# A hybrid decoder layer with the residual kept channel-major: stationary weight blocks in down and output products, square sums by a constant matrix

## The chip, the cores and the metric

The kernel runs on the 8 cores of one Trainium2 chip, the same program on each. The metric is the device time of the slowest core in microseconds (us). Times of single stretches come from one profiled execution, on its slowest core.

## What is computed

One layer over 2048 prompt tokens with 16 meta tokens ahead, and over short sequences of new tokens; all matrices have a model width of 1024. Cut to what matters:

```python
def rmsnorm(x, g):
    y = x * lax.rsqrt(jnp.mean(x * x, axis=-1, keepdims=True) + EPS)
    return y * g

def swiglu(x, wg, wu, wd):                     # wg, wu: 1024 x 2816, wd: 2816 x 1024
    return (jax.nn.silu(x @ wg) * (x @ wu)) @ wd

x = x + 0.5 * swiglu(rmsnorm(x, g1), w1g, w1u, w1d)
z = rmsnorm(x, gm) @ w_in + b_in               # 1536 columns: conv, gate, pool
u = z[..., :512] * jax.nn.sigmoid(z[..., 512:1024])
c = depthwise_causal_conv(u_ext, w_dw, b_dw)   # width 31
c = jax.nn.silu(layernorm(c, ln_g, ln_b))
q = multiscale_pool(p_ext, pos0, w_pool, pool_scale)
x = x + jnp.concatenate([c, q], axis=-1) @ w_out + b_out
x = x + 0.5 * swiglu(rmsnorm(x, g2), w2g, w2u, w2d)
y = rmsnorm(x, norm_final)                     # meta tokens dropped
```

The outputs are y and the last inputs of convolution and pooling.

## The kernel before

Each core takes one prompt sequence with its meta tokens (2064 tokens) and 16 of the short sequences of 4 tokens: 2128 tokens. They form two groups G of 1024 and 1104 tokens. Gate and up products work on token tiles (`TILES`): two of 512 in the first group, three of 368 in the second. There the weight blocks of 128 x 128 are stationary, the normalised activations move, channel-major in `xT` (channels on partitions, bf16), and one unit is eight products into `psg` (line 502) and eight into `psu` (line 507).

The residual is token-major: 17 blocks of 128 tokens (the last has 80) by 1024 channels, f32. It lies in DRAM as `xr` between phases and passes through six buffers `stg`. In the down product (line 540) the hidden columns of a block are stationary and 512 columns of the weights move: 22 products for each half of a block, into one of the two banks `psd`. The output product (line 582) is made likewise, with 8 products for a half. VectorE adds the residual (`residual`, line 974). ScalarE sums the squares of a row as it squares (`deviation`, line 738) and makes the root from logarithm and exponential (740, 742). VectorE multiplies by root and gain rows (`normalise`, 964), TensorE transposes the block in eight pieces into `pst` (`transpose`, 594), and ScalarE copies it to `xT` (`evacuate`, 771). The final norm is `finish` (1207). The output bias is added to `xr` in DRAM by accumulating transfers that POOL sends (`add_bias`, 1298).

The order of all work is written out by hand for each engine: start; gate and up of the first SwiGLU on group 0, its down phase, input product z, the same for group 1, output phase of group 0, second SwiGLU of group 0, output phase of group 1, second SwiGLU of group 1. The second output phase thus comes right after the down phase of group 0 in the second SwiGLU (the third down phase). Convolution taps (line 1008) and pooling on VectorE, and the LayerNorm on all three engines (`ln_copies`, `ln_stats`, `ln_var`, `ln_std`, `ln_scale`, `ln_shift`, `ln_out`: 795 to 820 and 1087 to 1107), are strewn into the phases beside it by step numbers (`beside_first`, `beside_second`, `ln_first`, `ln_second`). Each engine works off its list in order. Silu needs another function table on ScalarE than logarithm and exponential.

Queues: POOL sends the weights (f32 in DRAM, bf16 in a ring of 11 slots), each when its slot is free. SP sends the loads of x and part of the last stores, ScalarE the other stores. At the start SP sends two blocks of x, the gain rows `g1` (512 KB), then further blocks; POOL sends the first weights when the second block has landed, the second weights after the fifth, the rest after the eighth. A first run of small products (`warm`) fills TensorE's time until then.

## Time and profile before

| | us |
|---|---|
| median of 3 runs | 1175.55 |
| profiled execution, its own time | 1175.59 |
| its span on the slowest core | 1174.0 |
| spans of the eight cores | 1170.1 to 1174.0 |
| TensorE busy | 1151.2 (98%) |
| VectorE busy | 658.3 (56%) |
| ScalarE busy | 409.2 (35%) |

The span runs from the first to the last instruction; the time has 1.6 us around it. The mean granted clock of TensorE lies between 0.993 and 0.998 of full speed on the eight cores.

The profile is read by engines, by stretches (busy time of each engine between two times), by lines of the kernel (groups of like instructions: count, busy time, mean duration, idle time ahead and what ended it) and in order of time. Products overlap in their pipeline, so the distance between starts tells more than a duration.

### The profile page before, as it was taken

The numbers are of one execution on the slowest core, as the hardware profiler recorded it, in microseconds if no ns is written. First come the engines' busy times: TensorE is split into PE (matmuls) and PEld (weight loads), VectorE is DVE, ScalarE is ACT, GpSimd is POOL, SyncE is SP. The second block draws the span as 40 slices with busy tenths as digits, with TensorE's granted clock in tenths as the row PEclk, the third lists the DMA queues.
The fourth block names the chain that finished last, engine by engine and source line by source line (L and its number), as shares of the span: only waits on it lengthen the run. The fifth ranks groups of instructions, "written<-read, shape, count | busy, mean of one in ns | idle before, by whom it ended". The sixth has DMA issues, their size and how long they took to land.

```text
span 1174.0 us, 18745 instructions; the slowest of 8 cores (1170.1 to 1174.0 us)
## 1 busy us (share of the span) xinstructions
PE 1151.2 (98%) x6356; PEld 606.1 (52%) x6356; DVE 658.3 (56%) x769; ACT 409.2 (35%) x747; POOL 98.0 (8%) x176
## 2 busy tenths in 40 slices
PE   5999999999999999999999999999999999999997
PEld 4444444445566666444655444444444666666443
DVE  3133223542999999835377889999466322222222
ACT  6268511224313211243665313211476411111212
POOL 1100000010111110000100111111000100000000
PEclk8999999999999999999999999999999999999999
DMA  8999943259856564323996998666348994444231
GB/s 204 192 214 200 212 84 76 108 125 202 140 108 109 108 106 71 84 105 96 197 158 200 219 138 126 108 119 124 114 113 284 214 159 73 72 73 69 78 90 51
DMA packets 44474, 156.26 MB, mean 133 GB/s; under 512 B 5760, under 2 KB 6912, under 8 KB 44352
## 3 DMA queue, kind: packets, MB, share of 16 engines
q0 software_dynamic: 24848, 89.63, 46.6%
q1 hardware_dynamic: 13200, 43.55, 12.2%
q10 hardware_dynamic: 6336, 21.87, 4.8%
q8 instruction: 57, 0.93, 0.3%
q14 instruction: 33, 0.27, 0.1%
HBM read 209.50 MB, written 36.37 MB: 209 GB/s over the span
## 4 chain that ended last, share of the span: by engine, by line
PE 96%; DMA 2%; ACT 1%; issue 1%; SPq 0%; DVE 0%; ACTq 0%; DVEq 0%; POOLq 0%
PE psg L502 30%; PE psu L507 30%; PE psd L540 28%; PE psd L582 5%; PE pst L594 2%; DMA sb_stg<-xp 1%; DMA sb_w<-wgu 1%; ACT sb_xa L820 0%; PE psd L602 0%; PE psu L614 0%; PE psg L613 0%; PE psd L559 0%; ACT sb_xa L771 0%; DVE sb_stg L974 0%; SPq L1350 0%
## 5 line engine op out<-in xcount | busy, mean ns | idle before, releaser
L540 PE MATMUL psd<-sb_w,sb_h 128*128 128x512 bf16 (+1 forms) x1496 | 326.1, 379 | 0.0
L957 DVE TENSOR_TENSOR sb_h<-psu,sb_sg 128x368 bf16<-128x368 f32 (+1 forms) x220 | 131.7, 599 | 244.1 <-PE psu L507 226.6
L703 ACT ACTIVATE sb_sg<-psg 128x368 f32<-128x368 f32 (+1 forms) x220 | 115.6, 525 | 412.0 <-PE psg L502 389.1
L540 PEld LDWEIGHTS psd<-sb_w,sb_h 128*128 128x128 bf16 (+1 forms) x1496 | 147.6, 99 | 171.7
L502 PE MATMUL psg<-sb_xb,sb_w 128*128 128x368 bf16 x1200 | 211.5, 319 | 0.3 <-ACT sb_sg L712 0.3
L507 PE MATMUL psu<-sb_xb,sb_w 128*128 128x368 bf16 x1200 | 211.5, 319 | 0.0
L502 PE MATMUL psg<-sb_xa,sb_w 128*128 128x512 bf16 x800 | 190.3, 381 | 5.4 <-ACT sb_xa L771 3.0
L507 PE MATMUL psu<-sb_xa,sb_w 128*128 128x512 bf16 x800 | 189.4, 380 | 0.0
L738 ACT ACTIVATE sb_xn<-sb_stg 128x1024 bf16<-128x1024 f32 (+1 forms) x67 | 70.7, 1055 | 237.9 <-DVE sb_stg L974 231.6
L507 PEld LDWEIGHTS psu<-sb_xb,sb_w 128*128 128x128 bf16 x1200 | 117.4, 98 | 69.6
L502 PEld LDWEIGHTS psg<-sb_xb,sb_w 128*128 128x128 bf16 x1200 | 117.1, 98 | 70.3 <-issue 0.7
L974 DVE SCALAR_TENSOR_TENSOR sb_stg<-psd,sb_stg 128x512 f32<-128x512 f32 (+1 forms) x102 | 70.2, 690 | 139.5 <-PE psd L540 119.9
L1008 DVE SCALAR_TENSOR_TENSOR sb_xa<-sb_u,sb_consts,sb_xa 128x1024 f32<-128x1024 bf16 x104 | 129.1, 1277 | 0.0
L502 PEld LDWEIGHTS psg<-sb_xa,sb_w 128*128 128x128 bf16 x800 | 77.8, 98 | 96.4 <-issue 7.0
L507 PEld LDWEIGHTS psu<-sb_xa,sb_w 128*128 128x128 bf16 x800 | 78.5, 98 | 95.0 <-issue 1.1
L1008 DVE SCALAR_TENSOR_TENSOR sb_xb<-sb_u,sb_consts,sb_xb 128x1040 f32<-128x1040 bf16 x96 | 119.8, 1294 | 0.0
L1289 POOL DMA_DIRECT2D sb_w<-wgu x88 | 47.0, 541 | 600.4 <-PE psu L507 364.4
L964 DVE SCALAR_TENSOR_TENSOR sb_xn<-sb_stg,sb_rs,sb_gb 128x1024 bf16<-128x1024 f32 (+1 forms) x51 | 65.3, 1282 | 54.9 <-ACT sb_rs L742 52.1
L1289 POOL DMA_DIRECT2D sb_w<-wd x44 | 23.5, 534 | 289.8 <-PE psu L507 282.3
L1207 DVE SCALAR_TENSOR_TENSOR sb_stg<-sb_stg,sb_rs,sb_gb 128x1024 f32<-128x1024 f32 x16 | 20.5, 1284 | 29.3 <-ACT sb_rs L742 29.3
L594 PE MATMUL pst<-sb_ident,sb_xn 128*128 128x128 bf16 (+1 forms) x392 | 30.1, 221 | 6.6 <-DVE sb_xn L964 6.4
L594 PEld LDWEIGHTS pst<-sb_ident,sb_xn 128*128 128x128 bf16 (+1 forms) x392 | 26.0, 100 | 17.0 <-issue 7.3
(117 smaller groups left out, 565.1 us busy)
## 6 DMA issues: line engine op xcount, KB each, us to landing
sb_w<-wgu POOLq DMA_DIRECT2D x88, 512.0 KB, 14.9
sb_w<-wd POOLq DMA_DIRECT2D x44, 512.0 KB, 5.2
xr<-sb_stg ACTq DMA_DIRECT2D x32, 512.0 KB, 4.4
sb_stg<-xr SPq DMA_DIRECT2D x32, 512.0 KB, 5.3
sb_stg<-xp SPq DMA_DIRECT2D x30, 512.0 KB, 10.2
xr<-bout POOLq DMA_DIRECT2D x16, 512.0 KB, 8.8
sb_w<-win POOLq DMA_DIRECT2D x12, 512.0 KB, 16.9
yp<-sb_stg SPq DMA_DIRECT2D x8, 512.0 KB, 2.6
```

What stands on the lines that cost most here:

```text
L502: ins = e.matmul(psg[pair][:, 0:N], lhsT=gu_w(n, 0, kc), rhs=xT[G][:, kc, c0:c0 + N], start=(kc == 0), stop=(kc == KC - 1))
L507: ins = e.matmul(psu[pair][:, 0:N], lhsT=gu_w(n, 1, kc), rhs=xT[G][:, kc, c0:c0 + N], start=(kc == 0), stop=(kc == KC - 1))
L540: ins = e.matmul(psd[DNO[x] % 2][0:rows, :], lhsT=h[:, j, c0:c0 + rows], rhs=flat_w(n0, flat), start=(j == 0), stop=(j == JC - 1))
L582: ins = e.matmul(psd[DNO[x] % 2][0:rows, :], lhsT=lhs, rhs=w, start=(k == 0), stop=(k == KC - 1))
L594: ins = e.transpose(out=pst_of(v)[:, kc, 0:rows], in_=xn_t[n % NXN][0:rows, kc * 128:(kc + 1) * 128], identity=ident[0:rows, 0:rows])
L703: e.activation(out=dst[:, 0:N], in_=psg[UNIT_NO[u] % 2][:, 0:N], func=AF.Silu).then_inc(a_g.s, 1)
L738: e.activation(out=junk[0:rows, :], in_=stage(v)[0:rows, :], func=AF.Square, accum_out=ss[0:rows, n:n + 1]).then_inc(a_ss.s, 1)
L957: e.tensor_tensor(out=h[:, j, c0:c0 + N], in0=psu[UNIT_NO[u] % 2][:, 0:N], in1=sg_t[k][:, 0:N], op=ALU.mult).then_inc(v_un.s, 1)
L964: e.scalar_tensor_tensor(out=xn_t[XNO[v] % NXN][0:rows, :], in0=stage(v)[0:rows, :], scalar=rs[0:rows, n:n + 1], in1=gain[0:rows, :], op0= ...
L974: e.scalar_tensor_tensor(out=part, in0=psd[DNO[x] % 2][0:rows, :], scalar=scale, in1=part, op0=ALU.mult, op1=ALU.add).then_inc(v_x.s, 1)
L1008: ins = e.scalar_tensor_tensor(out=acc, in0=ubuf[:, c, k:k + Np], scalar=cc(C_WDW + c * CONV_W + k), in1=was, op0=ALU.mult, op1=ALU.add)
L1289: e.dma_start(out=ring[n % NW][:, :], in_=w_src(n), max_dma_last_dim=8192).then_inc(d_w[n % NW].s, 16)
```

## The change

The residual becomes channel-major, f32, in DRAM (`x0`, `xr`, `y`: eight rows of 128 channels by tokens) and on the chip. Its unit is a chunk: 128 channels of one token tile, in a ring of 15 buffers `xc`. The inputs are transposed and put together on the host, and the output is turned back there. Down and output products take weight blocks of 128 x 128 as stationary operand and move the tokens of a tile: a group of 22 or 8 products gives one chunk. In the last down phase the tiles are 448, 448 and 208 tokens wide (`LAST_TILES`); in the other ones as for gate and up.

The transposes, their copies, the gain rows, the identity and the accumulating bias transfers are gone. Gains and output bias are columns of the constants. The squares of a chunk are made by ScalarE in bf16; VectorE adds up squares of two to four chunks (`add_square`, grouped by `sums_of`), and TensorE multiplies each sum with a constant matrix (`norm_stats`), which puts the mean square of every token on all partitions. The root (`root`) is one logarithm and one exponential over a whole tile, and `normalise` is one pass per chunk. The steps of the LayerNorm have new places.

```diff
-BLOCKS = (tuple(range(0, 8)), tuple(range(8, 17)))
+LAST_TILES = ((0, 448), (448, 448), (896, 208))
-NSTG = 6
+NX = 15
+NACC = 4
+NSQ = 3
-LN_AT = (4, 3)
+LN_AT = ({11: 0, 14: 1}, {9: 0, 11: 1, 13: 2})
+def sums_of(kind, G, t):
+    if (kind, G, t) == ("n1", 0, 0):
+        return tuple((d,) for d in range(KC))
+    if kind == "n1" and G == 1:
+        return ((0, 1, 2, 3), (4, 5, 6, 7))
+    if kind == "d1" or (kind, G) == ("d2", 1):
+        return ((0, 1, 2, 3), (4, 5, 6), (7,))
+    return ((0, 1), (2, 3), (4, 5, 6), (7,))
```

On TensorE (sums, down product, output phase):

```diff
+            def norm_stats(v, g0=0, g1=KC):
...
+                for g in range(g0, min(g1, len(sums))):
+                    ch = (*v, sums[g][-1])
+                    if begins_sum(ch):
+                        e.wait_ge(a_sq.s, a_sq.at(ch))
+                    else:
+                        e.wait_ge(v_add.s, v_add.at(ch))
+                    e.matmul(bank[:, 0:n], lhsT=ones_ln[:, :], rhs=acc_of(ch)[:, 0:n], start=(g == 0), stop=(g == len(sums) - 1)).then_inc(pe_s.s, 1)
...
-                    ins = e.matmul(psd[DNO[x] % 2][0:rows, :], lhsT=h[:, j, c0:c0 + rows], rhs=flat_w(n0, flat), start=(j == 0), stop=(j == JC - 1))
+                    ins = e.matmul(psd[DNO[x] % 2][:, 0:N], lhsT=flat_w(n0, flat), rhs=h[:, j, c0:c0 + N], start=(j == 0), stop=(j == JC - 1))
...
+            def out_phase(G):
+                for _, _, t, d in chunks("out", G):
+                    out(G, t, d)
+                    if t and d == 1:
+                        norm_stats(("out", G, t - 1))
+                    if G == 1 and t == 0 and d == 0:
+                        norm_stats(("d2", 0, 1))
```

On ScalarE:

```diff
+            def square(ch):
...
+                e.activation(out=square_of(ch), in_=xs(ch), func=AF.Square).then_inc(a_sq.s, 1)
+                if ch[0] in ("d1", "out"):
+                    store(e, ch)
+            def root(v):
...
+                e.activation(out=rr[:, 0:n], in_=pss[VNO[v] % 2][:, 0:n], func=AF.Ln, scale=CC / D, bias=epsc[:, 0:1]).then_inc(a_lg.s, 1)
+                e.activation(out=rr[:, 0:n], in_=rr[:, 0:n], func=AF.Exp, scale=-0.5).then_inc(a_rs.s, 1)
+            def ln_second(n):
+                if n == 8:
                     ln_copies(1, 0)
...
+                elif n == 14:
                     ln_std(1, 2)
                     ln_out(1, 1)
...
+            def out_phase(G):
+                for ch in chunks("out", G):
+                    _, _, t, d = ch
+                    square(ch)
+                    if t and d == 1:
+                        root(("out", G, t - 1))
+                    if G == 1 and t == 0:
+                        if d == 0:
+                            root(("d2", 0, 1))
+                            ln_out(1, 2)
+                        if 2 <= d < 6:
+                            for i in (2 * d - 4, 2 * d - 3):
+                                store_y(e, ("d2", 0, 1, i))
```

On VectorE:

```diff
+            def normalise(ch):
...
+                e.scalar_tensor_tensor(out=dst, in0=xs(ch), scalar=cc(gain + d), in1=rr[:, 0:N], op0=ALU.mult, op1=ALU.mult).then_inc(v_xn.s, 1)
+            def residual(ch, x):
+                e.wait_ge(*x_landed(ch))
+                e.wait_ge(pe_d.s, pe_d.at(x))
+                if ch[0] == "out":
+                    e.scalar_tensor_tensor(out=xs(ch), in0=psd[DNO[x] % 2][:, 0:N], scalar=cc(C_BO + ch[3]), in1=xs(ch), op0=ALU.add, op1=ALU.add).then_inc(v_x.s, 1)
+                else:
+                    e.scalar_tensor_tensor(out=xs(ch), in0=psd[DNO[x] % 2][:, 0:N], scalar=0.5, in1=xs(ch), op0=ALU.mult, op1=ALU.add).then_inc(v_x.s, 1)
+            def add_square(ch):
+                if begins_sum(ch):
+                    return
...
+                e.tensor_tensor(out=x, in0=x, in1=square_of(ch), op=ALU.add).then_inc(v_add.s, 1)
...
             def beside_second(n):
                 if n < 8:
                     conv(3 - n % 2 if n < 7 else len(pending["conv"]))
...
+                elif n == 14:
                     ln_shift(1, 1)
                     ln_var(1, 2)
+                elif n == 15:
                     ln_prod(1, 2)
                     ln_scale(1, 2)
...
             def out_phase(G):
...
+                for n, ch in enumerate(seq):
+                    if n:
+                        add_square(seq[n - 1])
+                    residual(ch, ("o", G, t, d))
+                    if t and 2 <= d < 6:
+                        normalise(("out", G, t - 1, 2 * d - 4))
+                        normalise(("out", G, t - 1, 2 * d - 3))
+                    if G == 0 and n % 4 == 1:
+                        conv(1)
+                    if G == 1 and t == 0:
+                        if d == 0:
+                            ln_shift(1, 2)
+                        if 1 <= d < 5:
+                            normalise(("d2", 0, 1, 2 * d - 2))
+                            normalise(("d2", 0, 1, 2 * d - 1))
```

On SP and on POOL:

```diff
+            def load(ch):
...
+                if n >= NX:
+                    was = CHUNKS[n - NX]
+                    e.wait_ge(v_xn.s, v_xn.at(was))
+                    if stored(was):
+                        e.wait_ge(*store_landed(was))
...
-            e.wait_ge(*x_landed(("n1", 1)))
+            e.wait_ge(*x_landed(("n1", 0, 0, 3)))
             cast_load()
-            e.wait_ge(*x_landed(("n1", 4)))
+            e.wait_ge(*x_landed(("n1", 0, 1, 1)))
             cast_load()
-            e.wait_ge(*x_landed(("n1", 7)))
+            e.wait_ge(*x_landed(("n1", 0, 1, 7)))
             cast_load(NW - 2)
```

## Rows read from the trace of the kernel before

**Rows 1.** The page, engines: busy us (share of the span) and instructions.

```profile
PE 1151.2 (98%) x6356; PEld 606.1 (52%) x6356; DVE 658.3 (56%) x769; ACT 409.2 (35%) x747; POOL 98.0 (8%) x176
```

**Rows 2.** Stretches: from:to, length, busy us of each engine, granted clock, DMA share, GB/s.

```profile
0.00:20.10 20.10, 11.88 (x128) 11.13 (x129) 5.79 (x10) 11.91 (x23) 1.19 (x6) 0.83 0.87 227
20.10:36.48 16.38, 10.86 (x64) 5.40 (x65) 5.83 (x5) 12.11 (x23) 6.27 (x12) 0.90 0.83 153
36.48:880.40 843.92, 843.10 (x4497) 428.71 (x4498) 560.74 (x629) 306.89 (x542) 74.69 (x129) 1.00 0.67 136
880.40:916.00 35.60, 34.22 (x198) 17.05 (x195) 22.39 (x27) 24.42 (x48) 3.36 (x7) 1.00 0.84 269
916.00:1167.20 251.20, 251.15 (x1475) 143.79 (x1472) 61.71 (x96) 51.90 (x110) 12.54 (x24) 1.00 0.47 95
```

**Rows 3.** Order of time, TensorE: start, us until the last ends, line, count.

```profile
244.15 0.61 PE L594 MATMUL pst<-sb_ident,sb_xn 128*128 128x128 bf16 x8
244.60 14.41 PE L540 MATMUL psd<-sb_w,sb_h 128*128 128x512 bf16 x66
258.84 0.61 PE L594 MATMUL pst<-sb_ident,sb_xn 128*128 128x128 bf16 x8
...
924.44 1.41 PE L502 MATMUL psg<-sb_xb,sb_w 128*128 128x368 bf16 x8
...
939.40 1.41 PE L502 MATMUL psg<-sb_xb,sb_w 128*128 128x368 bf16 x8
```

**Rows 4.** Lines, TensorE: count, busy us and mean ns, idle before.

```profile
L540 PE MATMUL psd<-sb_w,sb_h 128*128 128x512 bf16 (+1 forms) x1496 | 326.1, 379 | 0.0
L594 PE MATMUL pst<-sb_ident,sb_xn 128*128 128x128 bf16 (+1 forms) x392 | 30.1, 221 | 6.6 <-DVE sb_xn L964 6.4
```

**Rows 5.** Lines by shape, VectorE: residual, convolution tap, 368-column pass, LayerNorm shift.

```profile
L974 DVE SCALAR_TENSOR_TENSOR sb_stg<-psd,sb_stg 128x512 f32<-128x512 f32 x96 | 66.1, 690 | 129.1 <-PE psd L540 110.9 <-PE psd L582 18.1
L1008 DVE SCALAR_TENSOR_TENSOR sb_xb<-sb_u,sb_consts,sb_xb 128x1040 f32<-128x1040 bf16 x96 | 119.8, 1294 | 0.0
L983 DVE SCALAR_TENSOR_TENSOR sb_u<-sb_sg 128x368 bf16<-128x368 f32 x8 | 4.3, 541 | 9.6 <-ACT sb_sg L714 9.6
L1107 DVE TENSOR_TENSOR sb_xb<-sb_xb,sb_sg 128x1472 f32<-128x1472 f32 x3 | 5.0, 1682 | 0.0
```

**Rows 6.** Order of time, ScalarE: a table load and four LayerNorm outputs of 368 columns.

```profile
871.54 1.28 ACT L820 ACT_TABLE_LOAD   x1
872.83 0.69 ACT L820 ACTIVATE sb_xb<-sb_xb,sb_consts 128x368 bf16<-128x368 f32 x1
...
873.43 1.85 ACT L820 ACTIVATE sb_xb<-sb_xb,sb_consts 128x368 bf16<-128x368 f32 x3
```

**Rows 7.** Lines by shape, ScalarE: squares of 368 and of 512 columns.

```profile
L796 ACT ACTIVATE sb_csq<-sb_xb 128x368 bf16<-128x368 f32 x6 | 3.0, 497 | 0.0
L796 ACT ACTIVATE sb_csq<-sb_xa 128x512 bf16<-128x512 f32 x4 | 2.5, 621 | 0.0
```

**Rows 8.** Order of time, start and tail: [idle before, releaser].

```profile
12.60 1.06 ACT L738 ACTIVATE sb_xn<-sb_stg 128x1024 bf16<-128x1024 f32 x1 [0.97 <-DMA sb_stg<-xp]
...
20.11 1.89 PE L502 MATMUL psg<-sb_xa,sb_w 128*128 128x512 bf16 x8 [1.07 <-ACT sb_xa L771]
...
28.34 3.18 PE L502 MATMUL psg<-sb_xa,sb_w 128*128 128x512 bf16 x8 [2.42 <-DMA sb_w<-wgu]
...
36.48 1.89 PE L502 MATMUL psg<-sb_xa,sb_w 128*128 128x512 bf16 x8 [1.94 <-ACT sb_xa L771]
...
1171.05 0.62 ACTq L469 DMA_DIRECT2D ys<-sb_gb  x1
```

**Rows 9.** The page, DMA issues: count, KB each, median us from issue to landing.

```profile
sb_stg<-xr SPq DMA_DIRECT2D x32, 512.0 KB, 5.3
sb_stg<-xp SPq DMA_DIRECT2D x30, 512.0 KB, 10.2
...
yp<-sb_stg SPq DMA_DIRECT2D x8, 512.0 KB, 2.6
```

More of the change, by code:

```diff
@@ L143, in down_seq, with out_seq @@
 def down_seq(f, G):
-    return [("d", f, b, i) for b, i in halves(G)]
+    return [("d", f, G, t, d) for _, _, t, d in chunks(f"d{f + 1}", G)]
+def out_seq(G):
+    return [("o", G, t, d) for _, _, t, d in chunks("out", G)]
 def ln_group(f, G):
@@ L483, in free_pair, with unit @@
                 return (a_g.s, a_g.at(was)), (v_un.s, v_un.at(was))
-            def unit(u, w):
+            def unit(u, w, between=None):
                 kind, G, j, t = u
@@ L1261, in _ @@
             for i, (j, t) in enumerate(gu_order(1, 0)):
+                if i in (0, 1, 2):
+                    for d in range(3 * i, min(KC, 3 * i + 3)):
+                        normalise(("out", 0, 1, d))
                 hidden(1, 0, j, t)
+                if i < 2:
+                    continue
                 if i in (2, 5, 8, 11):
```

783 lines of the change are left out of this document (310 added, 473 removed).

## The prediction

> **What bounds the kernel now.** Read the engine shares first: TensorE is busy for 1151.2 of 1174.0 us, VectorE for 56% [rows 1]. Then the table of stretches: from 36.48 to 880.40 TensorE lacks 0.8 us of the stretch, in the second output phase 1.4 (34.22 of 35.60), after it nothing until its last product at about 1167.15 [rows 2]. So a change pays by the TensorE time that it removes, and costs by the waits that it puts into stretches that have none. Another 13.7 us lie open in the first 36.5 (11.88 busy of 20.10, then 10.86 of 16.38) [rows 2], and 6.85 in the tail.
>
> **What a product costs.** The listed duration of a matmul is no price, since products overlap; the distance between starts is. 66 products of 512 columns lie between 244.60 and 258.84: 0.2158 each. 96 of 368 lie between 924.44 and 939.40: 0.1558 each. Eight transposes of 128 columns take from 244.15 to 244.60: 0.45 [rows 3]. A line through the first two is 0.417 ns a column and 2.2 ns a product; at 128 columns it gives 0.445 for eight, the third distance. I use it for the widths that before does not have: 448 columns 0.189, 208 columns 0.089.
>
> **The change on TensorE, part by part.** (1) Transposes: 51 blocks of eight. The first eight blocks lie in the start, which is costed by itself; 43 x 0.445 = 19.1, less 0.5 for the three blocks of 80 rows: **-18.6**. (2) Down products: before 1496 of 512 columns [rows 4], the 80-row blocks too, as the width is that of the moving weights: 323.0. After, tokens move: 704 of 512 (152.0), 528 of 368 (82.3), 352 of 448 (66.6), 176 of 208 (15.7): 316.6, **-6.4**. (3) Output products: 272 of 512, 58.7; after 128 of 512 and 192 of 368: 57.5, **-1.2**. (4) Square sums by the constant matrix, outside start and tail: 22 of 512, 27 of 368, 6 of 448: 4.7 + 4.2 + 1.1 = **+10.0**. TensorE's own sum: **-16.2**.
>
> **What is taken at nothing.** Residuals, squares, pair sums and normalisations of the down phases: a group lasts 22 x 0.2158 = 4.75 (512) or 3.43 (368) and covers them. VectorE's hardest step of 512 columns is a residual of 0.69, three convolution taps of 1.29 and a pair sum [rows 5]: 4.6 plus the sum. At 368 columns it is 0.54, two taps 2.58 and a sum. No row shows a bf16 pair sum; the nearest are the passes of 0.69 and 0.54, its upper end, and below lies nothing. I take half, 0.3. At the upper end seven steps run 0.2 over, 1.6 us in all. The Trainium skill, page "VectorE: DVE Perf Modes" (section on Mode 2x_1P), lets a packed 16-bit tensor_tensor give two results a cycle at 0.96 GHz; an estimate from that is 0.27 us for 512 columns, and no run here shows it. Whole tiles wait for one root now, but at the gate products three to five units of other work lie between: nothing. The 17 bias transfers of POOL become a column operand of the residual; POOL's queue gets shorter, but TensorE waits for no weight after 28.34: nothing. SP sends 160 chunk loads instead of 68 blocks through 15 buffers, each behind the normalisation and the store of the buffer's last user: nothing in the down phases, where at least four groups (13.7 us) lie between, against 5.3 to landing [rows 9].
>
> **What is not covered: the second output phase.** Its groups last only 8 x 0.1558 = 1.25, and the last LayerNorm tile, the root of the down output and its normalisation are queued there. Let 0 be the end of the last down group. VectorE has the third tile's variance after the group before: -4.75 + 0.1 + residual 0.69 + shift 1.68 + 0.54 = -1.74 [rows 5]. ScalarE then does a table load and two passes (1.28 + 1.0), a second load and four outputs of the second tile (1.28 + 2.5), and only then the square of the last down chunk (0.62) [rows 6, 7]: 4.96. TensorE has made the first output group (1.25) and three of four square sums (0.65) and stands from 1.9 to 5.0: **3.1**. Group two ends at 6.5. ScalarE goes on: square 0.5, load and root 2.5, load and four outputs of the third tile 3.8; it has the square of group two at 12.3. VectorE works in order: the pair sum of groups one and two stands ahead of the third residual, so that one ends at 13.2. Two PSUM banks let TensorE make groups three and four by 9; group five starts at 13.2: another **4.3**. Then VectorE's queue sets the pace (residual 0.54, two normalisations of 0.69, a sum every other time): group eight ends at 20.3, where 10.9 would do: **+9.4** in all. The two later tiles lose 0.5 each to the same pace, and the wait of 1.4 of before goes [rows 2]: **+9.0**. The ends: 3.1 - 1.4 = +1.7 if the queues catch up after the first wait, +16 if every late step repeats in the later tiles. I take the worked chain. In the first output phase groups last 1.73 and the same queue is just covered: +0.5 at its end. In the third down phase the first LayerNorm copies now follow a root: +0.75.
>
> **The table switches.** The load takes 1.28 and the output starts at once (871.54, 872.83) [rows 6]. The Trainium skill, page "ScalarE: Activation LUTs" (What ACT_TABLE_LOAD costs), adds a drain, 2.66 us a switch; the row has no such gap, and by the page the four switches of the chain would add 5.5, 1176 in all.
>
> **Start and tail.** The third 512 KB block landed by 12.60, with the gain rows ahead of it in SP's queue [rows 8]; the new first tile is as many bytes, in eight chunks. From 12.6: square 0.62, sum 0.43, two root passes 1.2, first normalisation 0.69: 15.6; eight normalisations, 0.6 apart, pace the first gate group to 20.5, against 22.0 [rows 8]. The second unit waited for weights until 28.34, the third for its columns until 36.48. The weights are now asked for some two us earlier, with 512 KB less ahead of them; but the second tile's root needs all eight chunks, table loads stand on both sides of it, and its normalisations pace that group to about 39, against 38.2. I take **+1**, between -4 and +4. Tail: the last store is issued by 1171.7 and the span ends at 1174.0, so 2.3 to land [rows 8]. After: residual, square, sum and two root passes of 208 columns, about 0.37 each with hand-offs: 2.0; eight normalisations 2.2; issue 0.4; landing 2.3: 6.9, against 6.85: **0**, give or take 1.
>
> **Sum.** -16.2 + 9.0 + 0.5 + 0.75 + 1 + 0 = -4.9. The profiled execution has a span of 1174.0 and a time of 1175.6, 1.6 around the span, and the median of the runs is the same (1175.55). 1175.6 - 4.9 = **1171**.
>
> **Rivals.**
> (a) The queues of the second output phase catch up and the start shrinks: -16.2 + 1.7 + 0.5, -2 at the start: 1160; 1156 if the first wait goes too and the start saves 4. For it: VectorE is busy for 56% only [rows 1]. Against: the order in the queues is fixed. Chance 0.28.
> (b) The chunk ring becomes late. The eighth output chunk reuses a buffer that is normalised at about 9, stored behind the third square at 14.2 and landed 2.6 later; a load of 5.3 lands at 22.1, where VectorE wants it at 20 [rows 9]: +2. It decides once a load takes over 3.2. If each takes the 10.2 that x took under load [rows 9], the eighth chunk of each of three tiles costs 5 more: +17, 1188, slower than before. For it: this phase moves 269 GB/s [rows 2]. Against: the bias traffic is gone and the chunks are smaller. Chance 0.14.
> (c) A table switch holds ScalarE for twice its row: 1.28 more for each of four in the chain, 1176. Against it stands the row. Chance 0.03. This is what the Trainium skill's page on ScalarE, named above, would make of the kernel.
> (d) TensorE's clock falls. In the first 20.1 us it was busy for 59% and the granted clock was 0.83; after the wait for weights eight products took 3.18 instead of 1.73, near the lower level of 1.2 GHz [rows 2, 8]. If both output phases run at that level, 24 x 1.25 + 16 x 1.73 = 58 us become 116, of which some 18 lie in waits already counted: +40, 1211. [...] Chance 0.05.
> (e) The removed transposes were hidden: excluded, they stand back to back with products [rows 3].
>
> **How the numbers follow.** The worked chain holds 0.5, (a) 0.28, (b) 0.14, (c) 0.03, (d) 0.05. The likeliest gives 1171, by itself 1164 to 1180. The range goes down to (a)'s end, 1156, and up to (b)'s, 1188. A difference of 2% (1152 or 1199) is about what a measurement of this kernel can tell from no change. Faster than that needs more than (a)'s best end: 0.06, taken from (a). Slower needs (d), or more late chunks than (b) prices: 0.08. Within: 0.86.
>
> **What would show it.** Right: the transposes' lines gone, down starts 0.2158 and 0.1558 apart, the gate stretches unchanged, and the second output phase with 9 to 10 us of idle TensorE, first for ScalarE's square of the last down chunk, then for the third residual; its first tile lasts about 20 us. Wrong: idle before down groups (VectorE or loads too late), a granted clock below 0.9 after 40 us, residuals released by loads (b), a steady gate stretch that begins past 40 us.

## The result, and the profile after

The changed kernel takes 1200.4 us (median of 4 runs, 1199.9 to 1200.8) against 1175.3: a ratio of 1.0214, 95% interval 1.0194 to 1.0234. It is slower; whether by 2% or more is open, as the interval spans 1.02. Runs in a slower state of the chip, in which one die shows a lower granted clock, are left out of all times here. The prediction was 1171, range 1156 to 1188. The profiled execution spans 1199.0 us on its slowest core (core 6), 25.0 more than before, and TensorE is the engine to look at again. The engines' line of the page, as [rows 1]:

```profile
PE 1148.4 (96%) x6330; PEld 616.8 (51%) x6330; DVE 695.2 (58%) x965; ACT 346.1 (29%) x611; POOL 82.5 (7%) x159
```

TensorE's busy time hardly fell, and it now stands still for 50.6 us instead of 22.8. The table of stretches of the changed kernel, cut where its own stages begin, with the columns of [rows 2]:

```profile
0.00:20.10 20.10, 11.26 (x106) 9.27 (x107) 5.50 (x13) 7.83 (x13) 0.86 (x5) 0.94 0.82 180
20.10:49.00 28.90, 19.95 (x53) 6.40 (x52) 8.86 (x15) 11.48 (x16) 6.55 (x12) 0.69 1.01 173
49.00:884.25 835.25, 829.74 (x4375) 426.68 (x4374) 576.10 (x737) 249.99 (x439) 62.94 (x119) 1.00 0.61 122
884.25:941.05 56.80, 37.98 (x206) 19.89 (x205) 33.80 (x62) 25.44 (x43) 0.53 (x1) 0.91 0.86 235
941.05:1191.00 249.95, 249.09 (x1598) 154.49 (x1595) 67.72 (x131) 50.20 (x99) 11.63 (x22) 1.00 0.38 80
```

The same table of the kernel before, between the same events (three gate units done; the second output phase's first product; the first gate product behind it), to 0.15 us (the phase runs from 880.27 to 916.22, so it lasts 35.95):

```profile
39.94:880.40 840.46, 839.64 (x4482) 427.14 (x4481) 560.05 (x628) 306.15 (x540) 74.69 (x129) 1.00 0.67 136
880.40:916.20 35.80, 34.42 (x201) 17.25 (x199) 22.55 (x28) 24.51 (x48) 3.56 (x7) 1.00 0.84 268
```

So the 25 us are: start +9.1 (49.00 against 39.94); the dense stretch -5.2 (835.25 against 840.46: 9.9 less work, 4.7 more waits); the second output phase **+21.0** (56.80 against 35.80); the last stretch, 941.05 to 1191.00, 249.95 against 250.95 (916.20 to 1167.15), -1.0; the tail 8.0 against 6.85, +1.2.

The start, TensorE and then POOL in order of time, to be held against [rows 8]:

```profile
19.67 3.57 PE L472 MATMUL psg<-sb_xa,sb_w 128*128 128x512 bf16 x8 [5.91 <-DMA sb_w<-wgu]
29.14 3.57 PE L472 MATMUL psg<-sb_xa,sb_w 128*128 128x512 bf16 x8 [3.51 <-DMA sb_w<-wgu]
41.19 0.38 PE L472 MATMUL psg<-sb_xa,sb_w 128*128 128x512 bf16 x1 [3.84 <-DVE sb_xa L904]
41.85 4.56 PE L472 MATMUL psg<-sb_xa,sb_w 128*128 128x512 bf16 x7 [0.28 <-DVE sb_xa L904]
...
10.26 0.66 POOL L1246 DMA_DIRECT2D sb_w<-wgu  x1 [9.56 <-DMA sb_xc<-x]
22.01 0.53 POOL L1246 DMA_DIRECT2D sb_w<-wgu  x1 [11.09 <-DMA sb_xc<-x]
```

The second unit gets its weight at 29.14, and the third waits until 41.19 for normalised columns; each runs slowly after its wait: 23.03 - 19.67 is 0.42 a product in the first, twice the 0.2158 of [rows 3], so the lower of the clock's two levels, 1.2 GHz (granted mean 0.69 in the stretch).

The second output phase, TensorE's four longest waits, and VectorE's wait behind the last of them:

```profile
889.43 0.38 PE L498 MATMUL pss<-sb_acc,sb_ones_ln 128*128 128x512 bf16 x1 [3.12 <-ACT sb_acc L697]
897.92 1.08 PE L565 MATMUL psd<-sb_xb,sb_xa 128*128 128x368 bf16 x4 [4.04 <-DVE sb_xc L912]
904.17 0.78 PE L565 MATMUL psd<-sb_xb,sb_xa 128*128 128x368 bf16 x4 [1.66 <-DVE sb_xc L912]
914.69 1.39 PE L565 MATMUL psd<-sb_xb,sb_xa 128*128 128x368 bf16 x4 [5.38 <-DVE sb_xc L912]
...
913.94 0.60 DVE L912 SCALAR_TENSOR_TENSOR sb_xc<-psd,sb_consts,sb_xc 128x368 f32<-128x368 f32 x1 [5.01 <-DMA sb_xc<-xr]
```

The first two are the waits of the predicted chain (3.1 and 4.3 there). The last is a residual load that came late, the eighth of the first tile. What runs beside the loads shows in POOL's rows, first of the changed kernel (first and last of eleven weight transfers), then of the kernel before:

```profile
844.56 0.53 POOL L1246 DMA_DIRECT2D sb_w<-wgu  x1 [38.79 <-PE psd L526]
...
884.95 0.53 POOL L1246 DMA_DIRECT2D sb_w<-wgu  x1 [2.92 <-PE psd L526]
```

```profile
869.32 0.53 POOL L1289 DMA_DIRECT2D sb_w<-wgu  x1 [0.33 <-issue]
912.64 4.24 POOL L1289 DMA_DIRECT2D sb_w<-wgu  x8 [42.79 <-PE psd L582]
```

Before, three gate weights are asked for and the other eight wait until the second-last output block is done (the description of the queues above, by which each weight goes when its slot is free, leaves this wait out). The diff dropped it with the bias transfers around it, so all eleven are now asked for by 885 and run on beside the residual loads and stores. The views of transfers between 880 and 900, changed kernel and then before; q0 is POOL's queue, with packets, MB and its share of the 16 engines' time:

```profile
q0 software_dynamic: 626, 2.27, 66.9%
...
sb_xc<-xr SPq DMA_DIRECT2D x4, 184.0 KB, 13.3
xr<-sb_xc ACTq DMA_DIRECT2D x3, 184.0 KB, 9.4
```

```profile
q0 software_dynamic: 64, 0.20, 4.9%
...
sb_stg<-xr SPq DMA_DIRECT2D x5, 512.0 KB, 6.0
xr<-sb_stg ACTq DMA_DIRECT2D x4, 512.0 KB, 5.6
```

A chunk of a little over a third of the bytes takes twice as long to land. The eighth load itself stands in the changed kernel's chain of work that ended last (start, us, what), behind the store of its buffer's last user:

```profile
898.35 7.86 DMA y<-sb_xc
906.32 7.47 DMA sb_xc<-xr
913.94 0.61 DVE sb_xc L912
```

### The profile page after: what moved, and what is told of

The parts are those of the page before. It is cut to its first block, busy times and chain, and to the rows that moved or that the text cites. A ratio compares the mean times of both kernels' runs of the same rounds, so it can differ in the third digit from the quotient of the medians.

```text
span 1199.0 us, 18904 instructions; the slowest of 8 cores (1186.5 to 1199.0 us)
## 1 busy us (share of the span) xinstructions
PE 1148.4 (96%) x6330; PEld 616.8 (51%) x6330; DVE 695.2 (58%) x965; ACT 346.1 (29%) x611; POOL 82.5 (7%) x159
## 4 chain that ended last, share of the span: by engine, by line
PE 87%; DMA 3%; ACT 3%; DVE 3%; issue 2%; SPq 0%; ACTq 0%; DVEq 0%; POOLq 0%
PE psu L479 30%; PE psg L472 30%; PE psd L526 24%; PE psd L565 2%; DMA sb_xc<-x 1%; DVE sb_xc L912 1%; DMA y<-sb_xc 1%; DVE sb_xb L904 1%; PE pss L498 1%; DMA sb_xc<-xr 1%; DMA sb_w<-wgu 1%; ACT L707 1%; ACT sb_rr L707 0%; DVE sb_xa L904 0%; ACT sb_xa L758 0%
## 5 line engine op out<-in xcount | busy, mean ns | idle before, releaser
L526 PE MATMUL psd<-sb_h,sb_w 128*128 128x512 bf16 (+3 forms) x1760 | 319.3, 343 | 0.4 <-DVE sb_xc L914 0.3
L526 PEld LDWEIGHTS psd<-sb_h,sb_w 128*128 128x128 bf16 x1760 | 170.6, 98 | 146.9 <-issue 1.1
L472 PE MATMUL psg<-sb_xa,sb_w 128*128 128x512 bf16 x800 | 194.9, 386 | 14.0 <-DMA sb_w<-wgu 9.4
L479 PE MATMUL psu<-sb_xa,sb_w 128*128 128x512 bf16 x800 | 191.8, 383 | 0.0
L914 DVE SCALAR_TENSOR_TENSOR sb_xc<-psd,sb_xc 128x512 f32<-128x512 f32 (+3 forms) x80 | 48.1, 601 | 133.7 <-PE psd L526 133.6
L697 ACT ACTIVATE sb_sq<-sb_xc 128x368 bf16<-128x368 f32 (+3 forms) x90 | 49.2, 547 | 160.0 <-DVE sb_xc L914 135.9
L697 ACT ACTIVATE sb_acc<-sb_xc 128x512 bf16<-128x512 f32 (+3 forms) x70 | 39.5, 565 | 138.6 <-DVE sb_xc L914 92.8
L926 DVE TENSOR_TENSOR sb_acc<-sb_acc,sb_sq 128x368 bf16<-128x368 bf16 (+3 forms) x90 | 33.3, 370 | 31.9 <-ACT sb_sq L697 31.8
L904 DVE SCALAR_TENSOR_TENSOR sb_xa<-sb_xc,sb_consts,sb_rr 128x512 bf16<-128x512 f32 x48 | 32.9, 743 | 18.4 <-ACT sb_rr L709 18.4
L904 DVE SCALAR_TENSOR_TENSOR sb_xb<-sb_xc,sb_consts,sb_rr 128x368 bf16<-128x368 f32 x72 | 40.4, 593 | 5.4 <-ACT sb_rr L709 5.4
## 6 DMA issues: line engine op xcount, KB each, us to landing
sb_xc<-xr SPq DMA_DIRECT2D x32, 256.0 KB, 20.7
```

Source lines behind the costliest of these rows:

```text
L472: ins = e.matmul(psg[pair][:, 0:N], lhsT=gu_w(n, 0, kc), rhs=xT[G][:, kc, c0:c0 + N], start=(kc == 0), stop=(kc == KC - 1))
L479: ins = e.matmul(psu[pair][:, 0:N], lhsT=gu_w(n, 1, kc), rhs=xT[G][:, kc, c0:c0 + N], start=(kc == 0), stop=(kc == KC - 1))
L526: ins = e.matmul(psd[DNO[x] % 2][:, 0:N], lhsT=flat_w(n0, flat), rhs=h[:, j, c0:c0 + N], start=(j == 0), stop=(j == JC - 1))
L697: e.activation(out=square_of(ch), in_=xs(ch), func=AF.Square).then_inc(a_sq.s, 1)
L904: e.scalar_tensor_tensor(out=dst, in0=xs(ch), scalar=cc(gain + d), in1=rr[:, 0:N], op0=ALU.mult, op1=ALU.mult).then_inc(v_xn.s, 1)
L914: e.scalar_tensor_tensor(out=xs(ch), in0=psd[DNO[x] % 2][:, 0:N], scalar=0.5, in1=xs(ch), op0=ALU.mult, op1=ALU.add).then_inc(v_x.s, 1)
```

## The experiments

Times are medians; "phase" is the second output phase in the profile, from its first product to the first gate product. An execution's start differs by 2 to 3 us from one to the next, so a phase says more of the phase than the whole does. The kernel before was run again beside each group of experiments and took 1175.3 to 1176.4; each ratio is to its own group's.

| kernel | us | phase |
|---|---|---|
| before | 1175.3 | 35.95 |
| changed | 1200.4 | 56.8 |
| e1: wait back | 1195.1 | 51.3 |
| e2: queue order | 1200.3 | 54.0 |
| e3: e1 + e2 | 1190.9 | 46.9 |
| e4: start order | 1193.0 | 56.1 |
| e5: products in the waits | 1198.8 | 55.2 |
| e6: e3 + e4 | 1187.0 | 45.5 |
| e7: before without the wait | 1192.8 | 50.4 |
| e8: e6 + 4 outputs aside | 1187.4 | 45.7 |
| e9: e6 + spread passes | 1187.3 | 45.5 |
| e10: e9 + third tile earlier | 1185.6 | 44.7 |
| e11: e12 + outputs in the down groups | 1182.2 | 47.0 |
| e12: e10 + states late | 1182.5 | 47.5 |
| e13: e11 + 8 outputs aside | 1181.6 | 46.1 |
| e14: e13 without the wait | 1185.5 | 52.6 |
| e15: e11 + 17 chunk buffers | **1172.7** | **36.8** |
| e16: changed + wait + 17 buffers | 1195.0 | 48.3 |

The phase is that of each execution's slowest core. The medians over the eight cores of the same executions are 35.95 before (up to 36.0), 53.9 for the changed kernel (49.3 to 56.8), 49.4 for e1, 54.5 for e2, 45.6 for e3, 49.8 for e7, 36.75 for e15 (36.7 to 36.9) and 48.5 for e16 (48.3 to 49.2). Where no load is late the cores agree to a microsecond; in the changed kernel they spread over 7.5.

**e1, the wait back; e7, the wait taken from before.**

```diff
+            cast_until(("wd", 1, 0, 2))
+            e.wait_ge(pe_d.s, pe_d.at(out_seq(1)[-2]))
             cast_load(len(WEIGHTS))
```

> The changed kernel with one wait put back that the change took from POOL's queue: the last eight gate weights are asked for only once the seventh-last output group of the second output phase is done, as before. Theory T (transfers): in the changed kernel eleven weight transfers are issued between 844.56 and 884.95 beside the residual loads, which then take 13 to 21 us to land; with the wait back they land in 4 to 7 us, the waits of VectorE for loads (9.7 us in five) fall under 2 us, the second output phase shrinks from 56.8 to about 45 (what the chain of the prediction gave), and the whole to about 1189. Theory Q (queues): the loads are late because the normalisations and stores before them are late in ScalarE's and VectorE's queues; then the 5.0 us wait for a load stays, the phase stays at 55 or more and the whole at 1198 to 1200.

Measured: 1195.1, ratio to before 1.0160 (1.0145 to 1.0176); the group waited for is the second-last. Loads land in 4.0 us again (19 of them between 850 and 920), yet one wait of 2.79 for a load stays and the phase is 51.3: 5.5 less, half of what was expected (4.5 less on the median core). e7 takes the one wait out of the kernel before:

```diff
-            e.wait_ge(pe_d.s, pe_d.at(("o", BLOCKS[1][-2], 1)))
             cast_load(len(WEIGHTS))
```

> The kernel before with POOL's wait ahead of the last gate weights taken out and nothing else: one part of the change alone. Theory T (transfers): the eight weight transfers that began at 912.64 begin from about 870 and lie beside the residual loads and stores of the second output phase, which already move 269 GB/s; loads of 5.5 us take 10 or more, the phase of 35.95 grows by 4 to 12, the whole to 1180 to 1187. Rival: the row-major blocks of 4 KB rows and the ring of six have room, the phase grows by less than 1.5 and the whole stays at 1175 to 1177.

Measured: 1192.8, ratio 1.0140 (1.0125 to 1.0155). Its phase in the table of stretches, and its transfers between 860 and 930:

```profile
883.30:933.80 50.50, 38.40 (x202) 18.25 (x201) 22.31 (x28) 24.67 (x48) 0.93 (x2) 0.93 1.02 239
```

```profile
sb_stg<-xr SPq DMA_DIRECT2D x7, 512.0 KB, 12.4
xr<-sb_stg ACTq DMA_DIRECT2D x7, 512.0 KB, 20.3
```

One line of the diff, alone, costs 17 us, 14.5 of them in this phase (50.42 against 35.95; 13.9 on the median core). The profiled execution's start, which the edit does not touch, was 3.1 later (883.33 against 880.27). In the changed kernel the line costs less, 5.2 by e1; that other waits cover part of it there is argued, not shown.

**e2, queue order; e3, both.** ScalarE's outputs of LayerNorm tiles two and three go from down group 14 and from behind the root to behind the third and sixth output square.

```diff
-                    ln_out(1, 1)
...
-                            ln_out(1, 2)
+                        if d == 2:
+                            ln_out(1, 1)
+                        if d == 5:
+                            ln_out(1, 2)
```

> The changed kernel with ScalarE's order in the second output phase changed: the outputs of the second and third LayerNorm tile move from ahead of the square of the last down chunk and from behind the root to behind the third and the sixth output square of the first tile, which also saves a table load; POOL's queue stays as it is in the changed kernel. Theory Q (queues): the waits of 3.12 for the square and 4.04 for the third residual go, the normalisations and the stores come some 5 us earlier and with them the load that was 5.0 us late: the second output phase falls from 56.8 to 44 to 47, the whole to about 1189. Theory T (transfers): the first wait goes, but the second load lands at 891.7 whatever the queues do and later ones follow it; the phase keeps at least two waits for loads of together 8 us or more and lasts 52 to 56, the whole 1196 to 1200.

> Both changes to the second output phase in one kernel: the wait back in POOL's queue, and the outputs of the two late LayerNorm tiles behind the third and the sixth output square. Alone they took 5 us (the phase 51) and 3 us (the phase 53.4) off. If the late transfers and the queue order are all there is, the phase is near its products, 38 to 40, and the whole 1182 to 1184. Theory R (ring): the buffer of the eighth output chunk of a tile is the one of the down chunk that is normalised only in this tile, so its load cannot land in time however early the queues are; then a wait for a load of 2 to 4 us stays in the first tile and one of 1 to 3 in the second, the phase is 43 to 47 and the whole 1187 to 1190.

Measured: e2 takes 1199.4 and 1201.3: no gain. The waits of 3.12 and 4.04 are gone, but VectorE still waits 9.2 us for five loads (9.7 for five in the changed kernel), and the phase of the median core is no shorter (54.5 against 53.9): theory T. With transfers and order both mended (e3) the whole falls by 9.5 and the phase to 46.9. A load is still 2.12 late, but it is the second tile's second chunk: the phase is in theory R's range, the whole 0.9 above it, and the late chunk is another than it named.

**e4, start order; e6.**

```diff
-                if (j, t) == (1, 0):
+                if (j, t) == (0, 0):
                     norm_stats(("n1", 0, 1))
```

and the last four squares, their sums, the root and the normalisations likewise.

> The changed kernel with the order of the start changed: the last four squares of the second tile, their sums and its root come right behind the first gate group instead of behind the second, and its normalisations ahead of the second group's product on VectorE. Nothing of the transfers is changed. Theory O (order): the third gate group waits at 41.19 because the root stands behind the second group, which waits for its weights until 29.14; with the new order it begins at 34 to 36, steady work some 5 us earlier than 49.0, the whole at about 1195. Theory B (bytes): the second tile's columns and the second weight share one stream of transfers that is full to 0.93, so the weights and the last chunks come later or as late; the gain is under 2 us, the whole 1198.5 to 1200.5.

> The wait back in POOL's queue, the new order in the second output phase and the new order of the start together. If the start's 6 to 7 us and the phase's gain add up, the whole is that of the kernel without the new start less 6.5: 1181 to 1183 by theory R, 1176 without it. If the start's gain is eaten by the later phases, no more than 3 less.

Measured: e4 1193.0, ratio 1.0145 (1.0128 to 1.0162): 7.4 less, theory O. The third unit begins at 36.3 instead of 41.19, and steady work at 41.20. In e6 3.9 of that remained, less than either sum expected: TensorE waited 3.82 at 120 for a silu behind a square whose chunk had not landed.

**e5, products in the waits.**

```diff
+                        norm_stats(("d2", 0, 1), 0, 2)
+                        warm(50)
+                        norm_stats(("d2", 0, 1), 2)
...
+                    if G == 1 and t == 0 and d == 3:
+                        warm(64)
+                    if G == 1 and (t, d) == (1, 0):
+                        warm(84)
```

> The changed kernel with 50, 64 and 84 products of 128 columns with the constant matrix, whose results nobody reads, put into TensorE's three long waits of the second output phase (at about 56 ns each they last 2.8, 3.6 and 4.7 us, less than the waits of 3.12, 4.04 and 5.38). Theory C (clock): the granted clock falls because TensorE stands still; kept busy it stays at 1.0, output groups stay at 1.25 instead of up to 2.5 us, TensorE's own work in the phase falls by about 6 us and the phase by 3 to 6: the whole 1194 to 1197. Against C: the queues and loads set the pace behind each wait anyway, so faster groups only wait longer and the whole stays within 1.5 us of 1200.4.

Measured: 1198.8; the clock stays at 0.97 in the phase (0.91 without), the phase is 1.6 shorter, the whole 1.6. The slow clock follows the waits, but is mostly hidden by what comes behind them: theory C's clock, not its gain. With loads never late no run prices it.

**e8, e9, e10: VectorE's load and the ring.** e8 lets four normalised chunks leave the ring; e9 spreads the normalisations (and takes the third LayerNorm tile one group earlier); e10 moves one tile of the start and the sums of two gate units as well.

```diff
# e8
-                dst = xs(ch) if kind == "d2" else xT[G][:, d, c0:c0 + N]
+                dst = xT[G][:, d, c0:c0 + N] if kind != "d2" else sg_t[d][:, 0:N] if aside(ch) else xs(ch)
# e9
-                        if 1 <= d < 5:
-                            normalise(("d2", 0, 1, 2 * d - 2))
-                            normalise(("d2", 0, 1, 2 * d - 1))
+                        if d:
+                            normalise(("d2", 0, 1, d - 1))
# e10
-                gate_up(1, 0, j, t, ("out", 0, 1) if n == 0 else None)
+                gate_up(1, 0, j, t)
+                if n == 0:
+                    norm_stats(("out", 0, 1))
```

> As the kernel with all three changes, and the normalised output of the first four chunks of the last down tile is written to the four LayerNorm scratch tiles instead of in place, so that their residual buffers come free at the normalisation and not at the landing of its store. Theory R (ring): the wait for the eighth load of the first tile goes, the phase shortens by 2 to 5 to 39 to 43, the whole to 1176 to 1179. If the load itself is what is late (the transfers share one limit of about 300 GB/s), the phase shortens by less than 1.

> As the kernel with the wait back, the new queue order and the new start (second output phase 45.5, whole 1187), with VectorE's work of that phase spread: the third LayerNorm tile's passes are done in the last three down groups, and the normalisations come one behind each residual instead of two behind four of them. Theory V (VectorE's pace): two normalisations of 0.70, a residual of 0.52 and a sum of 0.3 make 2.2 a step where a group lasts 1.25, and two LayerNorm passes of 1.69 stand ahead; spread, a step is 1.5, the waits for residuals (10.6 us) fall to 3 to 5, the phase lasts 37 to 40, the whole 1179 to 1181. Rival (transfers): a tile of the phase loads and stores 3 MB and the transfers move no more than 300 GB/s, so the loads set the pace once VectorE does not: waits for loads appear, the phase stays at 42 or more and the whole at 1184 or more.

> As the kernel with the spread passes, and two more: the squares, root and normalisations of the third tile of the start come one weight pair earlier, so that the load that waits for its buffer has 7 us more (with the new start it held a square and with it TensorE for 3.8 us at 120), and the last square sums of both output phases stand behind the first gate unit instead of inside it (waits of 0.85 to 1.9 us). Expected: 5 us less than the kernel with the spread passes alone, 1174 to 1176, which is the time of the kernel before, as the removed 16 us of TensorE are then set against about 3 us at the start, 2 to 4 in the second output phase beyond its products, 2 to 3 of waits in between and 1 in the tail. If the start's loads are late for another reason, 1178 or more.

Measured: e8 1187.4, e9 1187.3, e10 1185.6, phases 45.7, 45.5, 44.7. Neither VectorE's pace nor four places of the ring alone is what holds the phase; theory V fell, and the signs of e9's rival came: waits for loads of 3.2 us, where e6 has none. e10 was to save 5 us and saved 1.7; its wait in the start stayed too. Its square, in ScalarE's order of time, and the transfers between 60 and 110:

```profile
120.06 0.51 ACT L701 ACTIVATE sb_acc<-sb_xc 128x368 bf16<-128x368 f32 x1 [9.98 <-DMA sb_xc<-x]
```

```profile
sb_xc<-x SPq DMA_DIRECT2D x7, 184.0 KB, 24.5
ncs_old<-sconv SPq DMA_DIRECT2D x1, 832.0 KB, 43.2
```

**e12, states late; e11, ScalarE's outputs in the down groups.** e11 also takes the residual ahead of the pair sum.

```diff
# e11
-                    if n:
-                        add_square(seq[n - 1])
                     residual(ch, ("o", G, t, d))
+                    if n:
+                        add_square(seq[n - 1])
# e12, and in e11 too
-                if ch == ("n1", 1, 1, 3):
+                if ch == ("n1", 1, 2, 7):
                     e.dma_start(out=invc[:, :], ...
```

> As the kernel with all changes so far (whole 1185.6), with only SyncE's four transfers of the states moved behind the loads of the start. Theory S: the chunk load that took 40.7 us lands in under 20, the wait of TensorE for ScalarE of 3.2 us at 121 goes, the whole 1182 to 1183. If the load waits for the weights' transfers, the wait stays and the whole is 1185 to 1186.

> As the kernel with all changes so far (second output phase 44.7 with waits of 10, whole 1185.6), with four more: the outputs of the second and third LayerNorm tile are made inside the last two down groups; VectorE takes each residual before the pair sum of the chunk before, so that a late square no longer holds it; the normalisations start three groups later, and four of their outputs go to scratch tiles; SyncE's four transfers of the states come behind the loads of the start. Theory A (ScalarE's outputs): in the kernel with the spread passes the wait of 3.13 at the fifth group comes from the table load and four outputs ahead of a square, whose sum stands ahead of a residual; it goes, and the phase lasts 36 to 39. Theory S (SyncE's queue): the load that took 40.7 us in the start lies behind the state transfers in one queue; with these behind it the wait of 3.2 at 121 goes. Both right: 1174 to 1177. Only S: 1181 to 1183. Only A: 1178 to 1180. Neither (the transfers themselves set the pace): 1185.

Measured: e12 1182.5, 3.0 less than e10: theory S. The same seven chunk loads now land in

```profile
sb_xc<-x SPq DMA_DIRECT2D x7, 184.0 KB, 6.5
```

and the wait at 121 is gone. e11 gave nothing more in the whole (1182.2), and theory A fell: the phase is 47.0. Its first tile loses only 4.4 us to waits, but in the second TensorE waits 6.97 for a residual whose load VectorE awaited for 5.60. A delay removed ahead of a late load made the wait for it longer.

**e13, e14: no buffer waits for a store.**

```diff
-                dst = xs(ch) if kind == "d2" else xT[G][:, d, c0:c0 + N]
+                dst = xT[G][:, d, c0:c0 + N] if kind != "d2" else h32[:, d * 512:d * 512 + N] if aside(ch) else xs(ch)
```

> As the kernel with ScalarE's outputs moved and SyncE's state transfers late (phase 47.0, one wait of 6.97 for a load, whole 1182.2), but all eight normalised chunks of the last down tile go to the free hidden buffer, so that no residual buffer of the phase waits for a store. Theory R (ring): the load that was 5.6 us late waited for the normalisation, the store and its landing of a chunk normalised one tile earlier; the wait goes, the phase lasts 38 to 41, and the whole is 1174 to 1177. Theory S (rate): loads and stores of the phase move near their limit of about 300 GB/s; another load is late by as much, the phase stays at 45 or more and the whole at 1181 or more.

> The same kernel without POOL's wait ahead of the last gate weights, as the change left it. Theory T (transfers): eleven weight transfers beside the residual loads still cost; loads take 10 us and more, the phase grows by 5 to 15 us, the whole by as much, to 1180 to 1190. If the dropped wait only hurt because the ring or the queues were late too, the whole is within 2 us of the kernel with the wait.

Measured: e13 1181.6 and 46.1; e14 1185.5 and 52.6: the dropped wait still costs 3.8, and 6.5 in the phase. e13's time and phase are those of its theory S, but its first ten microseconds speak against a limit by rate. The first thirty microseconds in the table of stretches:

```profile
876.20:886.20 10.00, 7.43 (x45) 4.20 (x43) 5.49 (x9) 9.50 (x16) 0.00 (x0) 1.00 0.10 38
886.20:896.20 10.00, 8.16 (x49) 4.52 (x50) 9.14 (x18) 3.06 (x6) 0.00 (x0) 1.00 0.85 247
896.20:906.20 10.00, 7.88 (x50) 4.40 (x49) 6.94 (x14) 4.03 (x8) 0.00 (x0) 1.00 1.08 273
```

Transfers are nearly idle for ten microseconds (share 0.10), then full (1.08), and TensorE waits. The buffers of the next tile come free only at the normalisations, so its 1.5 MB of loads meet the stores.

**e15, 17 more buffers; e16, these without the queue order.** e15 also gives up the four outputs aside of e11 and takes the last down tile's root and normalisations one group later.

```diff
+INH = [ch for ch in CHUNKS if ch[:2] == ("out", 1)][7:]
...
+            if ch in INH:
+                c = JC * HMAX // 2 - (len(INH) - INH.index(ch)) * 368
+                return h32[:, c:c + 368]
```

> As the kernel with ScalarE's outputs moved and SyncE's state transfers late, and the last 17 of the 24 residual chunks of the second output phase are loaded into the hidden buffer, free since the last down product, all at the phase's start, instead of into ring buffers as these come free; the root of the last down tile comes one group later, behind the second output square. Theory R (ring): the loads were held back; 3.1 MB land in the first 11 us, when the transfers stood idle before, no residual waits for a load, the phase lasts 36 to 39 and the whole is 1171 to 1175, below the kernel before. Theory S (rate): the bytes of the phase need their time wherever they start; the stores and loads stay in one another's way, waits for loads of 4 us and more remain, the phase stays at 43 or more and the whole at 1179 or more.

> The changed kernel with late loads taken away only: POOL's wait ahead of the last gate weights put back, and the last 17 residual chunks of the second output phase loaded into the hidden buffer at the phase's start. ScalarE's and VectorE's order is that of the changed kernel, and so is the start. If the prediction's chain prices the queues rightly, no residual waits for a load, the waits of 3.1 and 4.0 to 4.4 stay, and the phase lasts 44 to 46 (predicted 45.0), the whole 1188 to 1190. If the queues cost more than the chain says, the phase stays at 48 or more and the whole at 1192 or more; if the two long waits came from late loads too, they go, and the phase is under 42.

Measured: e15 takes 1172.7, ratio **0.9973** (0.9960 to 0.9986), 0.3% below the kernel before. Its phase:

```profile
875.90:888.00 12.10, 10.02 (x62) 5.50 (x60) 8.17 (x14) 10.33 (x18) 0.00 (x0) 1.00 0.82 229
888.00:900.00 12.00, 10.49 (x65) 6.08 (x66) 11.08 (x22) 5.15 (x10) 0.00 (x0) 1.00 1.07 353
900.00:912.70 12.70, 12.62 (x82) 7.75 (x81) 11.33 (x25) 5.93 (x12) 0.52 (x1) 1.00 0.98 272
```

The transfers are busy at once, TensorE lacks 3.7 us of 36.8, and the clock stays at 1.00: theory R, on all eight cores (36.7 to 36.9). It moves 353 GB/s for 12 us, so the limit of about 300 GB/s that the rivals of e8, e9 and e13 weigh is not there. e16 has the early loads with the changed kernel's queues: no residual waits for a load, and the phase is 48.3. Its three tiles (eight groups each):

```profile
885.30:906.00 20.70, 14.50 (x69) 7.53 (x67) 13.95 (x22) 14.10 (x22) 0.00 (x0) 0.84 0.82 279
906.00:920.10 14.10, 11.36 (x69) 6.29 (x68) 9.80 (x21) 6.34 (x11) 0.00 (x0) 1.00 0.63 212
920.10:933.60 13.50, 11.42 (x70) 6.39 (x69) 9.75 (x21) 5.05 (x10) 0.53 (x1) 1.00 0.70 215
```

So of the 20.9 us by which the slowest core's phase grew, 12.4 remain when no load is late (48.3 - 35.95), and late loads add 8.5 (56.8 - 48.3). On the median core they add 5.4 (53.9 - 48.5), which is what the whole lost by them (1200.4 - 1195.0). On top of e1's wait the early loads give nothing in the whole (1195.0 against 1195.1) and 0.9 in the median phase; they pay only with the queues reordered as well (e15).

## Why the prediction was wrong

By stretch, the prediction's terms are +1 at the start, -10.5 in the dense stretch, +6.8 in the second output phase, -2.2 in the last stretch and 0 in the tail; measured were +9.1, -5.2, +21.0, -1.0 and +1.2. Nearly half of the miss is the second output phase, over a quarter the start.

**TensorE's own sum** (-16.2). In the dense stretch the prediction's terms come to -11.8 (34 blocks of transposes -14.8, the second down phase -3.2, square sums +6.2), and the busy time fell by 9.9. The last down phase, 1107.41 to 1191.00, takes 83.6, where the terms give 66.6 + 15.7 + 1.1 = 83.4. So this step was right to about two microseconds.

**What was taken at nothing.** The down phases held: one wait of 0.34 for a residual in 49.00 to 884.25, none for a load. The pair sum of 512 columns takes 0.42, where 0.3 was taken (30 of them, 421 ns each). Nothing hung on it. The Trainium skill, page "VectorE: DVE Perf Modes" (Mode 2x_1P), has a packed 16-bit tensor_tensor give two results a cycle, which led to the estimate of 0.27 us at 0.96 GHz. The trace agrees with that rate: passes of 208, 368 and 512 columns take 0.262, 0.343 and 0.421, so a column adds 0.52 ns; some 0.15 us a pass are fixed, which the estimate left out. The sentence that failed is the one on POOL: "POOL's queue gets shorter, but TensorE waits for no weight after 28.34: nothing". It asked who waits for the weights, and not what waits behind them. Eight transfers moved from 912.64 and later to between 858 and 885, and ran on into a phase that already moved 269 GB/s.

**The second output phase** (+9.0, measured +20.9). The +9.0 are waits alone; TensorE's own work there falls by 2.2 (seven blocks of transposes -3.1, output products -1.2, square sums +2.1), so the chain's phase lasts 42.6, and not 45 as the expectations of e1 and e16 have it. The chain's first two waits came as worked out, 3.12 and 4.04 for 3.1 and 4.3 (in e16, without late loads, the second is 2.70). With loads never late (e16) the phase is 48.3, 5.7 more than the chain's. Its first tile takes 20.7 for 20.3, by luck: TensorE stands still for 6.2 where the chain has 9.4, but its work takes 14.5 instead of 10.8, as part of it ran at the lower clock (0.84 granted), which the chain left out. The two later tiles, taken to lose 0.5 each and so to last 11.1, last 14.1 and 13.5: in each, normalisations that wait for the root (1.46 and 0.91 on VectorE) stand ahead of a residual that TensorE needs. So the term that was mis-sized with loads in time is that of the later tiles.

The other 8.5 are **rival (b)**, chance 0.14: the wait for the eighth load of the first tile is there, 5.01. The store ahead of that load was sent 14.1 into the phase, for 14.2 in the rival; but it took 7.9 to land where 2.6 was taken, and the load 7.5 where 5.3 was. Both prices were medians of the whole run before [rows 9], not of a stretch with eight more weight transfers in it. **Rival (d)**, the clock, is there as a follower of the waits; with late loads e5 prices it at 1.6. **Rival (c)** fell: the table loads keep their 1.283 (11 of one line), and at 889.94 and 892.66 the next activation begins 0.02 after the load. The Trainium skill's page "ScalarE: Activation LUTs" (What ACT_TABLE_LOAD costs) adds a drain of some 1.38 us, which no switch here shows.

**The start** (+1, measured +9.1). The first tile was normalised when worked out (first normalisation ends at 15.9, predicted 15.6), but its gate group ended at 23.0 and not at 20.5: its weight landed at 19.67, and its products took 0.42 each. The step that cost most is the second tile: its normalisations were placed by their own pace, and the squares ahead of the root stand in ScalarE's queue behind the silu of the second unit, which waits for a weight until 29.14. POOL asks for that weight at 22.01, 2.2 later than the 19.78 of before, where two microseconds earlier was assumed; the first weight is asked for at 10.26, as before (10.32). e4 took 7.4 back by order alone.

**First output phase and gate units** (+0.5, measured 4.7 of waits in the dense stretch). In the phase it is 0.99 and 0.43; the 0.86 and 1.06 for square sums inside the first gate unit behind it had no term. In e10, where the sums stand behind the unit, one of 0.36 is left. The third down phase shows two waits of 0.33 at its LayerNorm copies, where +0.75 was taken. **Tail**: +1.2, just over the 1 allowed: the first normalisation starts 2.55 after the last down product, for 2.0, and the eight take 2.85, for 2.2.

With the start's order, the loads and the queues mended, e15 stands at 1172.7. The work removed from TensorE is real (9.9 us in the dense stretch), but the change as made handed back all of it and 25 us more.

## What to carry to other kernels

When a diff removes a wait, ask what was queued behind it and where those transfers will now fall; holding a prefetch back can save more than having the data early does. When a stretch has several late things one behind another (a queue's order, a load, a buffer), mending one moves the wait to the next: the queues' order alone (e2) gave nothing, POOL's wait alone (e1) 5.2, both (e3) 9.5, and only with buffers as well did the stretch come near its products. A change that shortens the bounding engine's work pays only where the buffers and queues of the shortest groups have the slack that the old layout gave them.

## What the runs showed of the hardware

Transfers of three queues slow one another: in the kernel before, 512 KB residual loads took 6.0 us with the weights held (880 to 900), and 12.4 with them released (e7, 860 to 930). This agrees with the Trainium skill, page "DMA: Bandwidth & Descriptors" (Issuing engines are not separate DMA queues), which has the queues of all issuing engines run on the same sixteen engines.

What the rows of 1472 bytes, which 368 columns make, cost in rate is open. In e13 the stretch with share 1.08 moved 273 GB/s, 253 per full share. Before, with rows of 4 KB, the two queues of the residual had 84% of 28 us for 8.0 MB, 340 per full share:

```profile
q1 hardware_dynamic: 1063, 3.83, 43.9%
q10 hardware_dynamic: 1146, 4.18, 40.3%
```

(the view of transfers of the kernel before between 884 and 912: packets, MB, share). But the first stretch of e16, mostly with the same short rows, moved 279 GB/s at a share of 0.82, 340 per full share. So the row's length alone does not set the rate.
